# Encoder block on eight cores: transposes of retention, attention and more outer tiles moved from TensorE to DMA

## The diff under test

Outer tiles from 24 on are transposed by DMA except where t % 4 is 3: 66 tiles instead of 44. The load of tile s waits in addition for the key product of tile s - 13. The 3 MB weight transfer at s = 24 becomes eight parts, one at every sixth load from 40 to 82. ScalarE squares two tiles rather than six before its first copy, and the first three own x tiles are loaded at tile 90. All `kt`, `z`, `tq` and `ta` become DMA transposes issued by SyncE (SP) straight from the source tile to its target; the PSUM slots, the PE fillers and the ScalarE copies are gone. ScalarE's group norm moves from behind all fillers of a retention tile to behind the third. `qn`, `tn` and `att` stay single buffers, now free when the transfer has landed.

```diff
+    XT0 = 24
+    DMA_T = [t for t in range(XT0, NO) if t % 4 != 3]
+    PE_T = [t for t in range(NO) if t not in DMA_T]
...
     def sp_state(e):
...
-        for t in range(XT0, NO, 2):
+        for m, t in enumerate(DMA_T):
...
             if m >= 4:
-                e.wait_ge(t_k, t - 7)
+                e.wait_ge(t_k, DMA_T[m - 4] + 1)
             e.dma_start_transpose(out=xTl[m % 4], in_=xr[t % RX]).then_inc(d_xtl[m % 4], 16)
...
             if s >= RX:
                 e.wait_ge(t_j, 8 * ((s - RX) // 8) + 8)
+                e.wait_ge(t_k, s - 12)
             e.dma_start(out=xr[s % RX], in_=x_d[128 * (NOWN + s):128 * (NOWN + s + 1), :]).then_inc(d_xr[s % 8], 16)
...
-            if s == 24:
-                e.dma_start(out=w_kv, in_=win_v[:, :, C_RK:C_RK + 1536]).then_inc(d_wkv, 16)
+            if s >= 40 and s % 6 == 4 and s <= 82:
+                k = (s - 40) // 6
+                e.dma_start(out=w_kv[:, k, :], in_=win_v[:, k, C_RK:C_RK + 1536]).then_inc(d_wkv, 16)
...
+    def sp_ret(e):
+        def keys(n):
+            if n >= 2:
+                e.wait_ge(t_sc, n - 1)
+            e.dma_start_transpose(out=kTr[n % 2], in_=k_tok[:, n, :]).then_inc(d_kt[n % 2], 16)
+
+        e.wait_ge(a_sq2, NI)
+        e.wait_ge(a_p, 29)
+        keys(1)
+        e.wait_ge(a_p, 31)
+        keys(0)
+        for n in range(NOWN):
+            if n + 2 < NOWN:
+                keys(n + 2)
+            e.wait_ge(a_tn, n + 1)
+            e.dma_start_transpose(out=retn(n), in_=tn).then_inc(d_rt[n % 2], 16)
...
         def group_norm(n):
             e.wait_ge(v_nmr, n + 1)
             if n >= 1:
-                e.wait_ge(t_z, n)
+                retn_there(e, n - 1)
...
-            for g in FB[i]:
+            for j, g in enumerate(FB[i]):
...
+                if j == 2:
+                    group_norm(i)
+            if len(FB[i]) < 3:
+                group_norm(i)
...
+    def sp_att(e):
+        def queries(n):
+            e.wait_ge(v_qn, 2 * n + 2)
+            if n >= 2:
+                e.wait_ge(t_s, 6 * (n - 2) + 6)
...
+            e.dma_start_transpose(out=qTb[n % 2].rearrange("p c g t -> p (c g) t"), in_=qn).then_inc(d_qt[n % 2], 16)
+
+        def attention(n):
+            e.wait_ge(v_att, 2 * n + 2)
+            if n and n % 4 == 0:
+                e.wait_ge(v_g, 2 * n)
+            e.dma_start_transpose(out=attT[:, :, 128 * (n % 4):128 * (n % 4 + 1)], in_=att).then_inc(d_ta[n % 2], 16)
...
         def square(i):
...
             if i >= 2:
-                e.wait_ge(t_qt, i // 2)
+                queries_there(e, i // 2 - 1)
```

More of the change, by code:

```diff
@@ L246, in own_normalise, with row_of, hT_of @@
                                op0=ALU.mult, op1=ALU.mult).then_inc(v_hn, 1)
+    def row_of(q):
+        return NT - 1 if q == 0 else NOWN if q == 1 else 17 - q
+    def hT_of(q):
+        return hT_halo[:, :, 0:128] if q == 0 else hT_halo[:, :, 128:256] if q == 1 else hT_tile(17 - q)
     def sp_state(e):
@@ L253, in sp_state @@
         e.dma_start(out=oblk, in_=const_d[:, cidx["oblk"] * 128:(cidx["oblk"] + 1) * 128]).then_inc(d_oblk, 16)
-        for t in range(XT0, NO, 2):
-            m = (t - XT0) // 2
+        e.wait_ge(v_w, 1)
+        for m, t in enumerate(DMA_T):
+            if t == 90:
+                for q in range(3):
+                    i = row_of(q)
+                    e.dma_start(out=xf[q], in_=x_d[128 * i:128 * (i + 1), :]).then_inc(d_xf[q], 16)
             e.wait_ge(d_xr[t % 8], 16 * (t // 8 + 1))
             if m >= 4:
-                e.wait_ge(t_k, t - 7)
+                e.wait_ge(t_k, DMA_T[m - 4] + 1)
             e.dma_start_transpose(out=xTl[m % 4], in_=xr[t % RX]).then_inc(d_xtl[m % 4], 16)
@@ L297, in act_state @@
                          scale=lgrep[:, 4 + h:5 + h]).then_inc(a_exp, 1)
-        for s in range(1, LEAD):
-            square(s)
+        square(1)
+        done = 2
         for t in range(NO):
-            if not by_dma(t):
-                m = n_made(t)
+            if t in PE_T:
+                m = PE_T.index(t)
                 e.wait_ge(t_tp, m + 1)
                 if m >= 3:
-                    e.wait_ge(t_k, made_tile(m - 3) + 1)
+                    e.wait_ge(t_k, PE_T[m - 3] + 1)
                 e.activation(out=xT[m % 3], in_=tpb[m % 2], func=AF.Copy).then_inc(a_xt, 1)
[L307 to L310, removed]
+            while done < NO + 3 and done <= min(t + LEAD, 2 * t + 2):
+                if done < NO:
+                    square(done)
+                else:
+                    own_square(e, done - NO)
+                done += 1
     def dve_state(e):
@@ L402, in own_transposes @@
         if q < 2:
-            e.wait_ge(a_xt, n_made(NO))
+            e.wait_ge(a_xt, len(PE_T))
         else:
@@ L412, in pe_state @@
         for t in range(STEPS):
-            if t < NO and not by_dma(t):
-                m = n_made(t)
+            if t in PE_T:
+                m = PE_T.index(t)
                 e.wait_ge(a_sq, t + 1)
@@ L434, in pe_state @@
                 s = t - 1
-                if by_dma(s):
-                    m = (s - XT0) // 2
+                if s in DMA_T:
+                    m = DMA_T.index(s)
                     e.wait_ge(d_xtl[m % 4], 16 * (m // 4 + 1))
@@ L439, in pe_state @@
                 else:
-                    e.wait_ge(a_xt, n_made(s) + 1)
-                    xTs = xT[n_made(s) % 3]
+                    e.wait_ge(a_xt, PE_T.index(s) + 1)
+                    xTs = xT[PE_T.index(s) % 3]
                 if s == 0:
@@ L460, in build @@
     PS_BKV = [6, 7]
[L462 to L466, removed]
     def sp_own(e):
[L469 to L472, removed]
+        for q in range(3, NI):
+            e.wait_ge(v_hn, q - 2)
             i = row_of(q)
@@ L638, in bwd_kv @@
             o.then_inc(t_bkv, 1)
-        e.wait_ge(d_wkv, 16)
+        e.wait_ge(d_wkv, 128)
         e.wait_ge(v_kp, NO)
@@ L683, in build @@
     d_wro = sem("d_wro")
-    t_kq, a_kq, t_q, a_q, v_q = sem("t_kq"), sem("a_kq"), sem("t_q"), sem("a_q"), sem("v_q")
+    d_kt, d_rt = [sem("d_kt%d" % j) for j in range(2)], [sem("d_rt%d" % j) for j in range(2)]
+    t_q, a_q, v_q = sem("t_q"), sem("a_q"), sem("v_q")
     a_pf, p_kf, t_kv, t_sc, v_su, v_at = sem("a_pf"), sem("p_kf"), sem("t_kv"), sem("t_sc"), sem("v_su"), sem("v_at")
     t_o, v_st, v_mv, v_rsin, p_rs, v_nmr = sem("t_o"), sem("v_st"), sem("v_mv"), sem("v_rsin"), sem("p_rs"), sem("v_nmr")
-    a_tn, t_z, a_z = sem("a_tn"), sem("t_z"), sem("a_z")
+    a_tn = sem("a_tn")
     t_rg, a_rg, v_rg, v_gr, p_gr = sem("t_rg"), sem("a_rg"), sem("v_rg"), sem("v_gr"), sem("p_gr")
@@ L715, in ret_fillers @@
                 qs = [("qp", i + 3)]
-            z = [("z", i - 1)] if i else []
-            kt = [("kt", i + 2)] if i + 2 < NOWN else []
             if t == 0:
-                FB[i] = z + kt + qs + g
+                FB[i] = qs + g
             else:
                 FA[i] = g[0:1]
-                FB[i] = g[1:2] + z + g[2:3] + kt + qs + g[3:]
+                FB[i] = g[1:3] + qs + g[3:]
         return FA, FB
     FA, FB = ret_fillers()
-    RPRO = [("kt", 1), ("qp", 0), ("qp", 1), ("kt", 0)]
-    r_order = RPRO + [g for i in range(NOWN) for g in FA[i] + FB[i]] + [("z", LAST)]
+    RPRO = [("qp", 0), ("qp", 1)]
+    r_order = RPRO + [g for i in range(NOWN) for g in FA[i] + FB[i]]
     r_place = {g: u for u, g in enumerate(r_order)}
@@ L731, in r_bank, with keys_there, retn_there @@
         return PS_R[r_place[g] % 4]
-    def r_seq(kind, i):
-        return (1 - i if i < 2 else i) if kind == "kt" else i
+    def keys_there(e, n):
+        e.wait_ge(d_kt[n % 2], 16 * (n // 2 + 1))
+    def retn_there(e, n):
+        e.wait_ge(d_rt[n % 2], 16 * (n // 2 + 1))
     def r_free(e, g):
@@ L749, in r_read @@
         kind, i = g
[L750 to L754, removed]
+        if kind == "qp":
             e.wait_ge(v_q, i + 1)
@@ L780, in scores @@
         def scores(n):
-            e.wait_ge(a_kq, r_seq("kt", n) + 1 if n else 2)
+            keys_there(e, n)
             e.wait_ge(a_q, 2 * (n // 2) + 2)
@@ L941, in act_ret @@
                     act_ret_filler(e, g)
-            group_norm(i)
+                if j == 2:
+                    group_norm(i)
+            if len(FB[i]) < 3:
+                group_norm(i)
     def dve_ret_filler(e, g):
@@ L965, in dve_ret_filler, with dve_gated @@
                                    op1=ALU.mult).then_inc(v_rg, 1)
[L966 to L972, removed]
+    def dve_gated(e, b):
+        retn_there(e, 4 * b + 2)
+        retn_there(e, 4 * b + 3)
+        e.wait_ge(v_rg, 8 * b + 8)
+        for m in range(4):
+            e.tensor_tensor(out=gated(b, m), in0=gated(b, m), in1=uR[m].rearrange("p (n t) -> p n t", n=4),
+                            op=ALU.mult).then_inc(v_gr, 1)
     def dve_ret(e):
@@ L1029, in dve_ret @@
             statistics(i)
-            for g in FB[i][0:3]:
+            if i and i % 4 == 0:
+                dve_gated(e, i // 4 - 1)
```

(61 more changed lines are left out.)

## What the kernel has to compute

```python
h = _rmsnorm(x, norm_g)
rq, rk, rv, rg, aq, ak, av, ag, mr, ma = _split_columns(einsum('bsd,de->bse', h, w_in))
ret = _group_norm(_bidir_retention(rq, rk * 128**-0.5, rv, ret_log_decay))   # 4 heads, dk 128, dv 256
y_r = einsum('bse,ed->bsd', silu(rg) * ret, w_ret_o)
att = _window_attention(rms(aq, q_norm_g), rms(ak, k_norm_g), av, attn_sink)  # 16 q heads, 4 kv heads, d 64
y_a = einsum('bse,ed->bsd', silu(ag) * att, w_attn_o)
out = x + einsum('bsd,de->bse', sigmoid(mr) * y_r + sigmoid(ma) * y_a, w_out)
# retention, one direction: state = state * gamma**128 + k_dec^T v;  o = (q k^T * decay) v + (q * q_dec) state
```

## The kernel as it stood

| | |
|---|---|
| median of 3 runs | 1284.33 us (1283.77 to 1287.2) |
| profiled execution, its own time | 1284.16 us |
| its span in the trace | 1282.6 us |
| span of the eight cores | 1277.1 to 1282.6 us |
| TensorE (PE) busy | 1168.0 us, 91% of the span |
| VectorE (DVE), ScalarE (ACT), GpSimd (POOL) busy | 56%, 47%, 24% |
| PE busy in 240 to 400 us (outer tiles) | 159.10 of 160 us |
| PE busy in 560 to 700 us (retention) | 124.33 of 140 us |
| PE busy in 860 to 1240 us (attention) | 339.25 of 380 us |
| DMA share in 240 to 400, 860 to 1240 us | 0.71, 0.11 |
| median from issue to landing: x load with cast; DMA transpose | 10.0 us x112; 5.0 us x44 |
| chain that ended last | PE 79%, issue 6%, ACT 6%, DVE 5% |

### Profiler output for the unedited kernel

The page is one execution under the profiler, slowest core; times in us unless marked ns, Lnnn a source line. Parts: engine busy times, 40 slices in busy tenths (PEclk is TensorE's granted clock), DMA queues, the critical chain, the costliest instruction groups (busy, mean ns, idle before and its releaser), DMA issues.

```text
span 1282.6 us, 22420 instructions; the slowest of 8 cores (1277.1 to 1282.6 us)
## 1 busy us (share of the span) xinstructions
PE 1168.0 (91%) x7072; PEld 592.1 (46%) x7196; DVE 724.2 (56%) x1512; ACT 608.2 (47%) x932; POOL 301.6 (24%) x331
## 2 busy tenths in 40 slices
PE   1999999999999989988889899987889899989998
PEld 0554444444444444446555544433434444444443
DVE  4455555555555756656746634544566575566333
ACT  4754444444444257645555554434654555555200
POOL 3211111111100013221313214222235344243110
PEclk9999999999999989999999999998999999999999
DMA  9996776677775118214000096400120000003167
GB/s 162 144 155 94 105 115 99 100 107 105 110 115 100 49 51 164 66 23 61 2 1 1 3 140 101 66 1 1 24 43 2 1 2 1 1 1 67 66 207 252
DMA packets 83650, 93.37 MB, mean 73 GB/s; under 512 B 49872, under 2 KB 53200, under 8 KB 83536
## 3 DMA queue, kind: packets, MB, share of 16 engines
q0 software_dynamic: 29008, 52.50, 27.5%
q1 hardware_dynamic: 54528, 39.43, 12.5%
HBM read 124.48 MB, written 8.39 MB: 104 GB/s over the span
## 4 chain that ended last, share of the span: by engine, by line
PE 79%; issue 6%; ACT 6%; DVE 5%; POOL 2%; DMA 2%; DVEq 0%; ACTq 0%; POOLq 0%
PE ps_all L447 15%; PE ps_all L430 14%; PE ps_all L623 5%; PE ps_all L1213 4%; PE ps_all L1694 4%; PE ps_all L1404 4%; PE ps_all L1430 4%; PE ps_all L1439 4%; PE ps_all L875 4%; PE ps_all L861 3%; PE ps_all L1421 3%; PE ps_all L419 2%; PE ps_all L1249 2%; PE ps_all L853 2%; ACT arena L920 2%
## 5 line engine op out<-in xcount | busy, mean ns | idle before, releaser
L447 PE MATMUL ps_all<-arena 128*128 128x512 bf16 x872 | 211.2, 381 | 7.6 <-ACT arena L306 6.4
L430 PE MATMUL ps_all<-arena 128*128 128x512 bf16 x873 | 208.2, 379 | 1.2
L372 DVE TENSOR_TENSOR arena<-ps_all,arena 128x512 bf16<-128x512 f32 x112 | 77.5, 692 | 171.3 <-PE ps_all L447 169.5
L306 ACT ACTIVATE arena<-ps_all 128x1024 bf16<-128x1024 bf16 x68 | 69.6, 1024 | 199.7 <-PE ps_all L419 198.9
L447 PEld LDWEIGHTS ps_all<-arena 128*128 128x128 bf16 x896 | 87.6, 98 | 111.2 <-issue 8.3
L267 POOL DMA_DIRECT2D arena<-x x112 | 59.8, 536 | 315.5 <-PE ps_all L430 230.8
L430 PEld LDWEIGHTS ps_all<-arena 128*128 128x128 bf16 x896 | 85.1, 98 | 91.3 <-issue 0.3
L285 ACT ACTIVATE arena<-arena 128x1024 bf16<-128x1024 bf16 x112 | 117.9, 1053 | 9.6 <-DMA arena<-x 5.7
L1462 ACT ACTIVATE arena<-ps_all 128x1024 bf16<-128x1024 f32 x96 | 97.7, 1022 | 28.4 <-PE ps_all L1375 28.3
L623 PE MATMUL ps_all<-arena 128*128 128x512 bf16 x374 | 89.3, 388 | 3.6 <-ACT arena L479 3.1
L384 DVE SCALAR_TENSOR_TENSOR arena<-ps_all,arena 128x512 f32<-128x512 f32 x112 | 83.4, 745 | 0.0
(11 more groups left out here) (166 smaller groups left out, 1793.6 us busy)
## 6 DMA issues: line engine op xcount, KB each, us to landing
arena<-x POOLq DMA_DIRECT2D x112, 256.0 KB, 10.0
arena<-x SPq DMA_DIRECT2D x34, 512.0 KB, 5.5
arena<-w_in POOLq DMA_DIRECT2D x4, 2048.0 KB, 16.7
out<-arena SPq DMA_DIRECT2D x16, 512.0 KB, 3.8
arena<-w_in POOLq DMA_DIRECT2D x3, 1024.0 KB, 14.6
arena<-w_in POOLq DMA_DIRECT2D x1, 3072.0 KB, 26.0
arena<-w_in POOLq DMA_DIRECT2D x8, 256.0 KB, 11.4
arena<-w_ret_o POOLq DMA_DIRECT2D x1, 2048.0 KB, 19.7
```

The source lines that it names most:

```text
L430: o = e.matmul(banks[PS_J[u % 3]], lhsT=xr[s % RX][:, 128 * b:128 * (b + 1)], rhs=kp[s % RK], start=(j == 0), stop=(j == 7))
L447: o = e.matmul(banks[PS_K[s % 2]], lhsT=xTs[:, k, :], rhs=w_kg[:, k, :], start=(k == 0), stop=(k == 7))
```

## On the chip

New time over old: 1.0275, so slower.

The changed kernel takes 1320.97 us (median of 4 runs, 1315.24 to 1323.93) against 1285.08 us: 1.0275 times the kernel before, 95% interval 1.0259 to 1.0292. It is slower by 36 us; 1243 us was forecast.

A forecast was written before the change was run, and what follows sets the result against it. TensorE was taken to bound the kernel: 1284 us less 35 us of transposes, less 15 us of waits, plus 9 us for transfers to land, gives 1243 us, range 1222 to 1270 us.

The forecast's parts named there:

- near 0.95 of its limit: Outer tiles: DMA load from x loads, transposes and weight parts, near 0.95 for a while, with four buffers to cover it.
- The tile time: Outer tiles: four tiles last about 15.5 us, against 12.6 us of DMA loads and transposes.
- The price of a transpose: Outer tiles: each DMA transpose takes 1.8 us of the DMA engines, as does each load.
- over a tenth: Outer tiles: the weight parts add over a tenth to the DMA work of loads and transposes.
- 35 us of transposes: TensorE, outer tiles, retention and attention: removed transposes save 9.9 us, 21.6 us and 3.5 us, together 35 us.
- 9 us were set aside for landing: Retention and attention: transfers landing in 5.2 us delay query squares, VectorE and each stage's first keys and queries, costing 9 us.
- Half of 31 us of waits on TensorE: TensorE waits before tq (11.6 us), ta (3.6 us) and for the group norm (16.2 us): half saved, 15 us.
- The way to the other side: Outer tiles wait at 4.3 us a tile, not 3.9; later stages lose their gain: about 1298 us, chance of slower 0.11.

## Looking back

### Why the prediction was wrong

The forecast was 1243 us, 41 us faster; the kernel became 36 us slower. The main cause is that three of four outer tiles are transposed by DMA while cast loads run on the same DMA engines: TensorE waits 33.9 us for transposed tiles on the slowest core and 4.4 to 28.1 us on the others, and runs at its lower clock behind the waits. With the outer stage alone put back the kernel took 1289.4 us instead of 1321.0 us; with only the tile list put back (44 transposes for 66), and the rest of the stage kept as changed, 1287.8 us.

- Among the outer tiles DMA was to come near 0.95 of its limit, with four buffers to cover that. This step failed, in three ways. The tile time was misread: two products from start to start take 2 x 1.73 us and a quarter of a transpose group 0.11 us, so four tiles last 14.3 us, not 15.5 us; 12.6 us of DMA work and the weight parts fill that. The price of a transpose was held at 1.8 us and rose to 2.8 us (0.582 of 60 us for the packets of 12.5 transposes). And the buffers were counted but not their reach: with three of four tiles a buffer comes round every 5.3 tiles or 19 us, where it was 8 tiles or 29 us, while a transpose took up to 27 us to land (median 11.0 us, before 5.0 us). The one behind the longest wait went out 16 us before TensorE was ready for it and landed after 22.1 us. In 130 to 330 us 15 of 35 transposes were held back for a free buffer, none for its x tile, and the other 20 stood in SyncE's queue behind the ones ahead. Which of throughput and reach carries how much wasn't separated. Two measurements point to the reach: without the pacing of the loads (1323.3 us) the waits came once per burst of eight loads at a DMA share of 0.76, and with 44 transposes (1287.8 us) none came at a share of 0.99.
- The weight parts were priced as "over a tenth" of DMA. With the weights loaded once, at tile 24 where the DMA transposes begin, the kernel took 1304.2 us, so that tenth was worth 17 us; with 44 transposes the same parts cost nothing.
- 35 us of transposes were to leave the engine that bounds. They did, but where the engine then waits for something later, nothing is gained. The mechanism shows only with the other waits out of the way: with the outer tiles put back and three bulk weight loads of the later stages split or moved, the kernel took 1265.5 us, 20 us faster than before (ratio 0.9846, 0.9824 to 0.9867); 25 us of transposes are gone there. The kernel before was not measured with these loads split, but its TensorE waits for no DMA for over 0.5 us behind the first 60 us, so the gain is put down to the transposes.
- 9 us were set aside for landing, at 5.2 us a transfer. This was mis-sized, and it is why the retention and the attention gave nothing. Alone, a transpose there lands in 3.1 us, less than assumed. But each stage holds 2 MB weight loads. In the changed kernel (core 3) the two transposes of an attention tile and the 2 MB load of the attention's output weights are issued within 2 us, and the scores wait 11 us:

```profile
908.73 1.22 SPq L1608 DMA_TRANSPOSE arena<-arena  x1
909.11 0.96 POOL L1656 DMA_DIRECT2D arena<-w_attn_o  x1
910.58 1.22 SPq L1602 DMA_TRANSPOSE arena<-arena  x1
...
925.32 0.61 PE L1374 MATMUL ps_all<-arena 64*128 64x512 bf16 x2 [10.96 <-DMA arena<-arena]
```

  and so DMA's packets, in the 30 us around it and in the six from 916 to 922 us (queue: packets, MB, share):

```profile
q0 software_dynamic: 1040, 2.10, 40.3%
q1 hardware_dynamic: 2112, 0.52, 10.5%
...
q0 software_dynamic: 531, 1.09, 95.4%
q1 hardware_dynamic: 532, 0.14, 17.3%
```

  The query transpose is a quarter of a megabyte, but 1056 packets, about as many as the 2 MB load has (1040), and it lands when the load does. The Trainium skill, DMA: Bandwidth & Descriptors, section "Queues, rings and completion order", says that each DMA engine goes round between its queues a packet at a time; the trace agrees: while both queues have work, 916 to 922 us, they get 531 and 532 packets, although the bytes differ eightfold. With the outer tiles put back, splitting that load in eight gave 9.7 us (1279.8 us from 1289.4 us) and cut the wait behind it from 13.4 us to 1.5 us at most; splitting the 2 MB load near the retention's end and moving the one of the query weights behind that stage gave 14.2 us more (1265.5 us). A wait of 8.5 us behind the 2 MB load of w_out stayed.
- Half of 31 us of waits on TensorE were to be saved. The one for the group norm fell from 16.2 us to 8.8 us, as forecast. Those at the transposes of queries and attention outputs went, but 18.1 us at the attention's scores and 8.0 us at the retention's, both for DMA, came instead, and 9.5 us at the first key transposes of the stage between. With the bulk loads before that stage split or moved, that last one was 2.0 us.
- The way to the other side was named rightly (waits for transposed tiles, gains given back in the later stages), but priced at 1298 us and given 11%. It lacked that the slowest of eight cores counts: the outer stage ended between 444.7 and 485.8 us, where all cores had been within 1.7 us.

### What to carry to other kernels

Before work moves from an engine to DMA, price it in time to landing beside the largest load that can stand next to it, not alone, and set against it how far ahead the target buffers let it be issued: the buffers' number divided by the share of tiles that use them. Count packets besides bytes; split and space bulk loads in every stretch in which a small, many-packet transfer is waited for. Don't judge by a mean DMA share alone: with 44 transposes it was 0.99 and nothing was late, with 66 and unpaced loads it was 0.76 and the stage ended 36 us late. And look at all cores, since the slowest sets the time.

### What the runs showed of the hardware

- A DMA transpose of 128x1024 bf16 lands in 3.1 us alone and took up to 27 us beside cast loads of x and weights. Its share of the 16 engines was 1.4 us alone (8448 packets, eight transposes, 12.2% of 990 to 1080 us of the changed kernel), 1.8 us beside loads at a DMA share of 0.7, 2.8 us at a share above 1. The Trainium skill, DMA: Bandwidth & Descriptors, section "Issuing engines are not separate DMA queues", says that transfers issued by different engines interleave on the same 16 DMA engines; these three prices agree with that.
- A wait costs TensorE more than its length. After 6.5 us of idling, eight matmuls took 3.57 us instead of 1.89 us; after 13.4 us of it the granted clock was 0.81 over the next 12 us.
- Cores that do the same work without sharing data ended one stage up to 41 us apart once TensorE waited for DMA transposes, and another core was the slowest in each profiled kernel of that kind (core 6 in the changed kernel, core 4 with the weights loaded once, core 3 without pacing).
